# Query heads transposed in pairs, keys held in both partition halves, scores of even and odd heads on different array rows

**Trace summary.** How to read it: one execution, slowest core, us unless ns; L and a number is a source line. 1 busy time by engine, 2 the same in 40 slices (tenths; PEclk the granted TensorE clock), 3 DMA queues, 4 the chain that set the end, 5 groups by cost and what they waited for, 6 DMA issues and landing times. The chain is left out here.

```text
span 1811.9 us, 25799 instructions
## 1 busy us (share of the span) xinstructions
PE 1598.8 (88%) x7836; PEld 1176.7 (65%) x7836; DVE 1400.7 (77%) x1944; ACT 1191.7 (66%) x1552; POOL 521.5 (29%) x505
## 2 busy tenths in 40 slices
PE   7779999999999999949799886999999998999991
PEld 7657766666666666638688775676666665666661
DVE  5858888888888888855657575889888887888883
ACT  4228878787888787730334442788888787877770
POOL 1642333323233233110000055233333232233212
PEclk9689999999999999969779987999999999999996
DMA  6578999999999999860210246899999999999973
GB/s 243 179 218 282 364 359 366 370 364 363 357 351 368 347 366 353 313 210 7 77 52 1 94 147 212 281 366 366 373 366 372 361 359 351 354 363 355 351 253 110
DMA packets 154833, 514.03 MB, mean 284 GB/s; under 512 B 28960, under 2 KB 30560, under 8 KB 154720
## 3 DMA queue, kind: packets, MB, share of 16 engines
q1 hardware_dynamic: 121728, 437.42, 64.8%
q0 software_dynamic: 33024, 75.63, 17.1%
HBM read 485.60 MB, written 61.47 MB: 302 GB/s over the span
## 5 line engine op out<-in xcount | busy, mean ns | idle before, releaser
L978 DVE TENSOR_TENSOR split<-raw,split 128x1024 fp32r<-128x1024 f32 x780 | 920.1, 1220 | 76.8 <-ACT split L697 72.0
L1387 PE MATMUL psum<-split,xT 128*96 128x512 f32 (+1 forms) x3696 | 912.0, 403 | 15.9 <-DVE xn L1012 4.4
L697 ACT ACTIVATE split<-raw 128x1024 fp32r<-128x1024 f32 x780 | 785.9, 1054 | 134.0 <-DMA raw<-in_expert_w 123.8
L1387 PEld LDWEIGHTS psum<-split,xT 128*96 128x96 f32 (+1 forms) x3696 | 619.9, 171 | 259.3 <-DVE split L978 16.5
L657 POOL DMA_INDIRECT sums<-xn,work x128 | 186.4, 1456 | 813.6 <-ACT xn L824 481.7
L1387 PE MATMUL psum<-split,hT 128*96 128x512 f32 (+1 forms) x1584 | 388.6, 394 | 6.2 <-DVE hT L999 4.0
L1387 PEld LDWEIGHTS psum<-split,hT 128*96 128x96 f32 (+1 forms) x1584 | 257.7, 163 | 114.5 <-DVE hT L999 4.5
L989 DVE TENSOR_TENSOR xT<-psum,xT 128x384 fp32r<-128x384 f32 (+1 forms) x280 | 146.3, 564 | 84.6 <-ACT xT L702 84.3
L824 ACT ACTIVATE xn<-psum,work 96x1024 f32<-96x1024 f32 x128 | 142.0, 1109 | 101.3 <-PE psum L1387 100.8
L702 ACT ACTIVATE xT<-psum 128x768 fp32r<-128x768 f32 (+1 forms) x140 | 115.7, 826 | 102.0 <-PE psum L1393 97.4
L627 POOL COPY work<-work 96x1 int32 (+1 forms) x128 | 124.7, 974 | 0.2
(11 more groups left out here) (141 smaller groups left out, 1032.5 us busy)
## 6 DMA issues: line engine op xcount, KB each, us to landing
raw<-in_expert_w SPq DMA_DIRECT2D x768, 512.0 KB, 12.1
raw<-in_shared_w SPq DMA_DIRECT2D x12, 512.0 KB, 12.0
raw<-in_attn_wqkv SPq DMA_DIRECT2D x8, 768.0 KB, 6.8
rows<-work POOLq DMA_DIRECT2D x8, 512.0 KB, 7.4
sums<-xn SPq DMA_DIRECT2D x8, 512.0 KB, 6.8
xn<-sums POOLq DMA_DIRECT2D x8, 512.0 KB, 7.5
raw<-in_attn_wo SPq DMA_DIRECT2D x8, 512.0 KB, 4.3
xn<-in_x SPq DMA_DIRECT2D x4, 512.0 KB, 10.2
```

The costliest lines, as they stand in the source:

```text
L697: act.activation(split_slot(slot)[:, 0, cols], raw_slot(slot)[:, cols], ACT.Copy).then_inc(S[l]["head"], 1)
L978: dve.tensor_tensor(w[:, 1, cols], raw_slot(slot)[:, cols], w[:, 0, cols].bitcast(F32), ALU.subtract).then_inc(S[l]["tail"], 1)
L1387: mm = pe.matmul(out_ap, stationary(a), moving(b), start=first and k == 0, stop=last and k == len(PASSES) - 1)
```

**Starting point.**

| | value |
|---|---|
| time, median of 3 runs | 1806.16 us (1805.62 to 1809.98) |
| time of the profiled execution | 1813.72 us |
| its span | 1811.9 us |
| mean granted TensorE clock, share of full speed | 0.937 |
| TensorE matmul busy | 1598.8 us (88%) |
| TensorE weight load busy (overlaps the matmuls) | 1176.7 us (65%) |
| VectorE busy | 1400.7 us (77%) |
| ScalarE busy | 1191.7 us (66%) |
| first and last transpose of queries (L1627) start at | 878.7 and 1006.3 us |
| first and last score product (L1648) start at | 881.0 and 1009.2 us |

**Computes.**

```python
def _swa_attention(x, wqkv, bqkv, sinks, wo, bo, cos, sin):
    nb = seq // ATTN_BLOCK                       # 512 // 128 = 4 blocks
    qkv = x @ wqkv + bqkv
    q, k, v = jnp.split(qkv, ...)                # 16 query heads, 4 key heads of 64
    q = _apply_rope(q, cos, sin) * (HEAD_DIM ** -0.5)
    k = _apply_rope(k, cos, sin)
    ...
    kk = jnp.concatenate([previous block of k, kb], axis=2)
    vv = jnp.concatenate([previous block of v, vb], axis=2)
    s = jnp.einsum('bnqhgd,bnkhd->bnhgqk', qb, kk)
    s = jnp.where(valid, s, -jnp.inf)            # a band of 128 keys
    m = jnp.maximum(s.max(-1, keepdims=True), sink)
    p = jnp.exp(s - m)
    p = p / (p.sum(-1, keepdims=True) + jnp.exp(sink - m))
    o = jnp.einsum('bnhgqk,bnkhd->bnqhgd', p, vv)
    return o @ wo + bo
```

**Patch.** Two query heads, which lie side by side as 128 columns, are transposed in one instruction, so that an even head lands on partitions 0 to 63 and an odd one on 64 to 127. ScalarE writes every key head twice side by side into a new buffer (`keys_twice`, once per tile), so that the transposed keys lie in both halves of the partitions too. The score products of even heads then use partitions 0 to 63 and write one PSUM bank, those of odd heads use 64 to 127 and write the other, and the loop alternates between the two. VectorE masks the two banks in two instructions in place of one, so that each head's scores land where they did.

```diff
--- before.py
+++ after.py
@@ -229,7 +229,8 @@
     wo = split[:, 4 * UNIT:4 * UNIT + 2 * CHUNKS * D].rearrange("p (s c n) -> p s c n", s=2, c=CHUNKS)
     band_raw = at(raw, 3072, 2 * P)
     kT = at(raw, 4096, KV_HEADS, 2, P)
-    qT = [at(raw, 5120 + 512 * b, PER_KV, P) for b in range(2)]
+    qT = [at(raw, 5120 + 256 * b, PER_KV // 2, P) for b in range(2)]
+    k_twice = at(raw, 5632, KV_HEADS * 2 * HEAD)
     pT = at(raw, 6144, 2, PER_KV, P)
     q_nat = at(raw, 8192, TILES, D)
     bqkv = at(raw, 6144, QKV)
@@ -894,12 +895,23 @@
             act.wait_ge(s_qT, u + 1)
             if u >= 2:
                 act.wait_ge(s_score, u - 1)
-            act.activation(qT[u % 2][0:HEAD], ps_hT[0:HEAD, :].rearrange("p (h t) -> p h t", h=PER_KV),
+            act.activation(qT[u % 2], ps_hT[:, 0:2 * P].rearrange("p (h t) -> p h t", h=PER_KV // 2),
                            ACT.Copy).then_inc(s_qT_sb, 1)
             if g == 0:
                 act.wait_ge(s_kT, n + 1)
-                act.activation(kT[0:HEAD, :, n % 2, :], ps_list[0:HEAD].rearrange("p (g t) -> p g t", g=KV_HEADS),
+                act.activation(kT[:, :, n % 2, :], ps_list.rearrange("p (g t) -> p g t", g=KV_HEADS),
                                ACT.Copy).then_inc(s_kT_sb, 1)
+
+        def keys_twice(n):
+
+            act.wait_ge(s_roped, n + 1)
+            if n:
+                act.wait_ge(s_kT, n)
+            dst = k_twice.rearrange("p (g s j) -> p g s j", g=KV_HEADS, s=2)
+            src = k_nat[:, n, :].rearrange("p (g j) -> p g j", g=KV_HEADS)
+            act.activation(dst, src.unsqueeze(2).to_broadcast([P, KV_HEADS, 2, HEAD]), ACT.Copy).then_inc(s_kT_sb, 1)
+
+        keys_twice(0)
 
         def exponentials(u):
             keys = slice(0 if u // KV_HEADS else P, 2 * P)
@@ -933,6 +945,8 @@
                 wo_head(2 * i + 1)
             if 9 <= i < 9 + 2 * PIECES:
                 matrix_head(1, (i - 9) // PIECES, 1, (i - 9) % PIECES)
+            if i < UNITS - 1 and i % KV_HEADS == KV_HEADS - 1:
+                keys_twice(i // KV_HEADS + 1)
         dense(1)
         experts(1)
 
@@ -1291,11 +1305,14 @@
             dve.wait_ge(s_score, u + 1)
             if u >= 2:
                 dve.wait_ge(s_pT, u - 1)
-            sc = ps_xT.rearrange("p b (h k) -> p (b h) k", h=2)
-            mask = band[:, keys].unsqueeze(1).to_broadcast([P, PER_KV, width])
+            sc = ps_xT.rearrange("p b (h k) -> p b h k", h=2)
+            mask = band[:, keys].unsqueeze(1).to_broadcast([P, 2, width])
             buf = score[u % 2][:, :, keys]
-            dve.scalar_tensor_tensor(out=buf, in0=sc[:, :, keys], scalar=HEAD ** -0.5, in1=mask,
-                                     op0=ALU.mult, op1=ALU.add).then_inc(s_masked, 1)
+            by_bank = buf.rearrange("p (h b) k -> p b h k", b=2)
+            for b in range(2):
+                last = dve.scalar_tensor_tensor(out=by_bank[:, b], in0=sc[:, b, :, keys], scalar=HEAD ** -0.5,
+                                                in1=mask, op0=ALU.mult, op1=ALU.add)
+            last.then_inc(s_masked, 1)
             dve.wait_ge(s_masked, u + 1)
             link(dve.tensor_reduce(top, buf, AX.X, ALU.max))
             sink = negsink[:, g * PER_KV:(g + 1) * PER_KV]
@@ -1623,29 +1640,30 @@
             pe.wait_ge(s_roped, n + 1)
             if u:
                 pe.wait_ge(s_qT_sb, u)
-            for h in range(PER_KV):
-                mm = pe.transpose(ps_hT[0:HEAD, h * P:(h + 1) * P],
-                                  q_nat[:, n, (g * PER_KV + h) * HEAD:(g * PER_KV + h + 1) * HEAD], ident[:, :])
+            for h in range(PER_KV // 2):
+                mm = pe.transpose(ps_hT[:, h * P:(h + 1) * P],
+                                  q_nat[:, n, g * PER_KV * HEAD + h * P:g * PER_KV * HEAD + (h + 1) * P], ident[:, :])
             mm.then_inc(s_qT, 1)
             if g == 0:
-
+                pe.wait_ge(s_kT_sb, 2 * n + 1)
                 if u:
                     pe.wait_ge(s_o, u - 2)
                 for h in range(KV_HEADS):
-                    mm = pe.transpose(ps_list[0:HEAD, h * P:(h + 1) * P], k_nat[:, n, h * HEAD:(h + 1) * HEAD],
-                                      ident[:, :])
+                    mm = pe.transpose(ps_list[:, h * P:(h + 1) * P], k_twice[:, h * P:(h + 1) * P], ident[:, :])
                 mm.then_inc(s_kT, 1)
 
         def scores(u):
             n, g = divmod(u, KV_HEADS)
             pe.wait_ge(s_qT_sb, u + 1)
-            pe.wait_ge(s_kT_sb, n + 1)
+            pe.wait_ge(s_kT_sb, 2 * n + 2)
             if u:
                 pe.wait_ge(s_masked, u)
-            for h in range(PER_KV):
-                for b in ((1, 0) if n else (1,)):
-                    dst = ps_xT[:, h // 2, (h % 2) * 2 * P + b * P:(h % 2) * 2 * P + (b + 1) * P]
-                    mm = pe.matmul(dst, qT[u % 2][0:HEAD, h, :], kT[0:HEAD, g, (n - 1 + b) % 2, :], start=True, stop=True)
+            for b in ((1, 0) if n else (1,)):
+                for h in range(PER_KV):
+                    dst = ps_xT[:, h % 2, (h // 2) * 2 * P + b * P:(h // 2) * 2 * P + (b + 1) * P]
+                    rows = slice(h % 2 * HEAD, (h % 2 + 1) * HEAD)
+                    mm = pe.matmul(dst, qT[u % 2][rows, h // 2, :], kT[rows, g, (n - 1 + b) % 2, :],
+                                   start=True, stop=True)
             mm.then_inc(s_score, 1)
 
         def weights_transposed(u):
```

**After the run.** The edit saved 0.61% of the run time.

The changed kernel takes 1798.02 us (median of 6 runs, 1792.58 to 1799.14) against 1807.79 us (1803.4 to 1810.64) of the kernel before in the same runs. The ratio is 0.9939, 95% interval 0.9918 to 0.9961, so it is 0.6% faster, 7 to 15 us.

The account below looks back on a forecast made before the run. The prediction took TensorE to bound the attention. Savings of 11 us and some 2 us in scores and 3.5 us in transposes, together some 16 us, less 3 us, gave 1793 us, range 1785 to 1804.

Parts of the forecast that it names:

- TensorE bounds the attention, so what shortens its list shortens the kernel: In the attention TensorE is busy for 61.83 of 65 us from 920 to 985 us, so a shorter list shortens the kernel.
- 0.9 us from each of 12 full units, 11 us: Score matmuls of full units: even and odd heads side by side, loads included, save 0.9 us per unit, 11 us.
- Some 2 us in the 4 units of the first tile, which have half as many products: Scores of the 4 half units: some 2 us saved, at clock 0.50, with the projection weights' DMAs also setting the pace.
- About 0.2 us from the transposes of each unit, 3.5 us: Query transposes fall from 4 to 2, saving about 0.2 us in each of 16 units, 3.5 us.
- 3 us off, for pairs that overlap only in part: Discount of 3 us from the summed saving of some 16 us, for head pairs whose score products overlap only in part.
- What is added (two masks in place of one, four key copies) lies off the path: Two masks of about 0.69 us replacing one of 1.22 us, and four key copies on ScalarE, lie off the path.
- The rival that the loads stay one after another, near 1802.5 us: Main rival: score weight loads stay serial, only transposes count, about 1802.5 us; chance of within 0.3% was 0.28.
- The slower ending, by a clock that stays low for longer: Less busy TensorE keeps clock 0.50 some 20 us longer, costing about 10 us; without overlap near 1812 us; slower had chance 0.06.

**Why the prediction was right, and where its terms were off.**

Main cause: products on rows 0 to 63 and on rows 64 to 127 of the array run side by side, weight loads included. Sixteen score matmuls of a unit take 1.16 us in place of 2.05 us, and their loads 0.97 us in place of 1.86 us, on the engine that bounds the attention. From the first query transpose to the start of the last tile's projection the attention took 148.65 us before and 133.02 us after, 15.6 us less; the kernel went from 1807.79 to 1798.02 us. With as many transposes as before, put back into the changed kernel, it was still 12.0 us shorter than before (136.63 against 148.65 us). With the banks in turn but all heads on the same rows it was 148.66 us, not shortened at all. With the whole layout kept but the even heads listed ahead of the odd ones, so that the halves overlap only in part, the 16 matmuls took 1.71 us and the attention 140.94 us.

The forecast was 1793 us with a range from 1785 to 1804 us; the runs gave 1798.02 us and, made again, 1794.74 us. Term by term, with steps read from the start of one group of TensorE's matmuls to the start of the next, in the profiles before and after:

- *TensorE bounds the attention, so what shortens its list shortens the kernel.* Right from the second tile on, where it is still busy for 60.74 of 65 us; in the first tile only in part, as its item says.
- *0.9 us from each of 12 full units, 11 us.* Slightly small: at full clock the step from the scores to the next group fell from 1.98 to 1.09 us, and in the two full units that ran at half clock before it fell from 3.71 to 2.02 and 1.73 us. The 12 units sum to 12.6 us, a wait of 0.95 us that is named below left out.
- *Some 2 us in the 4 units of the first tile, which have half as many products.* Right as an amount: from the first query transposes to the end of these scores it took 22.15 us in place of 24.34 us, 2.2 us less, transposes included. But TensorE's own work there became 4.9 us shorter, and its waits grew from 7.94 to 10.65 us, mostly ahead of the last scores (4.07 to 5.41 us), where ScalarE's copy of the queries stands behind a copy that waits for a DMA (5.4 us, and 4.6 us before). That DMAs also set the pace there, the prediction had said.
- *About 0.2 us from the transposes of each unit, 3.5 us.* Right: with each pair transposed twice the attention was 3.6 us longer.
- *3 us off, for pairs that overlap only in part.* Wrong as a reason: pairs in turn overlap nearly whole, 0.97 us of loads being about half of 1.86 us. What did come off came from elsewhere:
- *What is added (two masks in place of one, four key copies) lies off the path.* This step failed. It compared busy times over the whole stretch and not when each copy is needed. The doubled keys of tile 1 stood on ScalarE behind copies that wait for a DMA, and TensorE was idle for 1.59 us until they came. From the query transposes ahead of them to the weight transposes behind them it took 3.13 us in place of 1.71 us, though the query transposes alone should have made it 0.42 us shorter: some 1.85 us lost. Once, in the third tile, VectorE's copy of the transposed weights came late, and TensorE lost 0.95 us; how much of that the second mask caused was not measured. Together that is 2.8 us.
- *The rival that the loads stay one after another, near 1802.5 us.* It fell with the loads at 0.97 us. Its evidence, that value products with half as many columns take as long, was sound for matmuls on all rows; it says nothing on loads into different halves.
- *The slower ending, by a clock that stays low for longer.* Not here: the clock rose for good some 7 us earlier, after a first rise that lasted about 3 us, and gave about 1 us, which the sum did not have. The danger is real, though: in the run that put the value products between the products of the two halves, the clock was 0.60 over 20 us that the kernel before spent at 0.95, and the kernel took 1828.96 us.

So the sum came near in part by luck: a discount of 3 us, given for one reason, met losses of 2.8 us that had another, while the scores and the clock gave more than forecast. What stays open: the attention is 15.6 us shorter in the profiles, while the two comparisons of whole kernels give 11 us (7 to 15) and 13 us (10 to 17). No profile shows a stretch where the difference is given back, and the stretches outside the attention vary by up to 7 us between executions; whether a part is lost there was not settled.

**What to carry to other kernels.**

Where TensorE bounds and a product contracts over 64 rows, lay the operands of every other product on the other half of the partitions, with its own PSUM bank as here (no run tried both halves in one bank), and put the two in turn in TensorE's list: here that took 16 float32 matmuls with their loads from 2.05 to 1.16 us. Transposing two 64-column heads as one 128-column block brings the layout of the queries for nothing and halves their transposes; the keys needed an added copy of 0.61 us for each tile. Copies that such a layout adds are cheap by busy time, but check what stands ahead of each in its engine's list when TensorE first needs it.

**What the runs showed of the hardware that was not expected.**

- Products of the two halves need not stand next to each other in the list. With 4 matmuls of one half ahead of 4 of the other, 8 took 1.23 us at half clock, against 1.22 us in turn and 2.07 us on one half; with 8 ahead of 8 at full clock, 16 took 1.71 us, against 1.16 us in turn and 2.05 us on one half. By the start times in that run's trace, two of the first 8 start within 0.02 us of each other (884.67 and 884.68 us), where on one half the second starts 0.37 us after the first; of the 16 in one full unit, the first starts at 935.31 us and two start together for the first time at 935.86 us, the fifth of the first half and, by the list, the first of the other. So in both lists a matmul started while three that stand ahead of it, on the other half, were still to come. Whether three is a limit was not measured beyond these two lists. The Trainium skill, in "TensorE: Matmul & The Clock Gate", section "The mechanism", says that matmuls start and end strictly in the order of the program. The trace differs by these starts.
- A group of 8 matmuls on 64 rows that stands between groups on 128 rows takes 1.09 us, 0.1 us more than half of a group of 16, so none of it is hidden behind its neighbours.
- The rise of the clock moved with the order of the work, by the granted clock in windows of 1 us. In the kernel after it went to full at about 913 us, back to half at about 917 us, while TensorE stood idle from 914.82 to 917.22 us, and to full again at about 920 us; in the kernel before it rose at about 927 us, and in the run with the value products between the two halves at 941 us, where TensorE had been idle for 3.42 us at about 922 us.
